# Seven block products in place of eight in the second half of a feed-forward

## The diff under test

In blocks 1 to 6 of the second and third run, the second half too is done with seven block products in place of eight. The 2x2 blocks are the two halves of the block's rows of D_FF (tile j = 0, 1) by the two halves of the output columns on the weight side, and the two token groups on the activation side. Each of the seven products has four output tiles, each a PSUM group of 2 x 3 matmuls. VectorE adds each to one of seven sums (three of them in the new `e167`, four in `y`), and in block 7 these are merged into `y` and scaled by the gate on ScalarE. The sums of activations (S1 to S4) are made by VectorE, with high parts by ScalarE. The sums of weights, for both halves, are made once in the first run, stored to DRAM (`tu_d`, `td_d`) and loaded by the later runs, which now load each weight slot by itself into a ring of six raw slots.

```diff
+            SEVEN = [b >= BLKS and 0 < b % BLKS < BLKS - 1 for b in range(NB_ALL)]
+            DOWN_SLOTS = [14 if x else KT for x in SEVEN]
+            DOWN_GROUPS = [28 if x else DN for x in SEVEN]
+            LOWS = [14 if x else 8 for x in SEVEN]
...
+            RAW = 6
+            DOWN_OPS = (("A11", None, 1), ("S3", 2, 7), ("A22", 3, 4), ("S1", 0, 5), ("S2", 1, 6), ("A12", None, 2), ("S4", None, 3))
+            OPS_READY = (2, 4, 7, 10, 12, 12, 14)
...
+                    def load_slot(s):
...
+                        if s - S_OWN >= RAW:
+                            sp.wait_ge(w_lod, s - RAW + 1)
...
+                        if n is not None:
+                            sp.dma_start(dst, td_d[blk - 1, q, :, TD_PLACE[n]]).then_inc(raw_in[r], 16)
...
+                            if SEVEN[b] and j == 1:
+                                seven_low_part(b, 1)
+                                seven_sum(b, 0)
+                                seven_sum(b, 1)
...
+                        if SEVEN[b]:
+                            seven_sum(b, 2)
+                            seven_sum(b, 3)
+                            accumulate_seven(b, 0)
+                            seven_sum(b, 4)
+                            seven_sum(b, 5)
+                            accumulate_seven(b, 1)
+                            seven_low_part(b, 7)
+                            accumulate_seven(b, 2)
+                            seven_low_part(b, 8)
+                            seven_low_part(b, 9)
+                            accumulate_seven(b, 3)
+                            seven_sum(b, 6)
+                            seven_sum(b, 7)
+                            accumulate_seven(b, 4)
+                            accumulate_seven(b, 5)
+                            seven_low_part(b, 10)
+                            accumulate_seven(b, 6)
+                            seven_low_part(b, 11)
+                            for d in range(7, 11):
+                                accumulate_seven(b, d)
...
+                    def accumulate_seven(b, d):
...
+                        dst = product_sum(n, w)[:, k]
+                        if blk == 1 and n in (1, 6, 7):
+                            v.tensor_copy(dst, src).then_inc(y_d, 1)
+                        else:
+                            v.tensor_tensor(dst, src, dst, ALU.add).then_inc(y_d, 1)
...
+                        if SEVEN[b]:
+                            for i, (name, _, _) in enumerate(DOWN_OPS):
+                                pe.wait_ge(alo_d, LOW0[b] + OPS_READY[i])
+                                for k in range(4):
+                                    s = SLOT0[b] + up_slots(b) + 2 * i + k // 2
+                                    g = group_down(b, 4 * i + k)
+                                    pe.wait_ge(w_lod, s + 1)
+                                    bank_free(pe, g - 6)
+                                    for h in range(2):
+                                        mm = three(u_ps[g % 6][:, 0:w], s, 2 * h + k % 2, operand(a_hi, s_hi, name, h, w),
+                                                   operand(a_lo, s_lo, name, h, w), h == 0, h == 1)
+                                    mm.then_inc(u_pe, 1)
```

More of the change, by code:

```diff
@@ L2663, in build @@
             w_ld, h_in = ff_w_ld, ff_h_in
+            ss_d, cm_d, gt_d, fx_d = sm("ss_d"), sm("cm_d"), sm("gt_d"), sm("fx_d")
+            td_in, td_s, td_out, tu_out = sm("td_in"), sm("td_s"), sm("td_out"), sm("tu_out")
+            raw_in = [sm(f"raw_in{i}") for i in range(RAW)]
             x1_in = [sm(f"x1_in{i}") for i in range(4)]
@@ L2741, in slot_source @@
                 b, i = locate(s)
+                if b >= BLKS:
+                    r = (s - S_OWN) % RAW
+                    eng.wait_ge(raw_in[r], 16 * sum(raw_loads(n) for n in range(S_OWN + r, s + 1, RAW)))
+                    return flat_glu[:, r * 512:(r + 1) * 512]
                 if i < up_slots(b):
@@ L2769, in a_place, with raw_loads, z_of, z_free @@
                 return f, slice(c * w, (c + 1) * w), w
+            def raw_loads(s):
+                b, i = locate(s)
+                return 1 if i < up_slots(b) or SEVEN[b] else 2
+            def z_of(b, j):
+                return zz if SEVEN[b] and j else z
+            def z_free(b, j, t):
+                return LOW0[b] + (t + 1 if j and not SEVEN[b] else 0)
+            def low_number(b, j, t):
+                return LOW0[b] + 4 * j + t
+            def operand(tiles, sums, name, h, w):
+                if name in ("S1", "S2"):
+                    return sums[:, (2 if name == "S2" else 0) + h, 0:w]
+                f, c = {"A11": (2 * h, 0), "S4": (2 * h, 0), "S3": (2 * h, 1), "A12": (2 * h + 1, 0), "A22": (2 * h + 1, 1)}[name]
+                return tiles[:, f, c * w:(c + 1) * w]
+            def seven_low(b, n):
+                return (("A11", 0), ("A11", 1), ("S3", 0), ("S3", 1), ("A12", 0), ("A22", 1), ("A22", 0), ("A12", 1),
+                        ("S1", 1), ("S1", 0), ("S2", 1), ("S2", 0), ("S4", 0), ("S4", 1))[n]
+            def seven_source(name, h):
+                if name in ("A11", "S3", "S2"):
+                    return (z[0], z[3])[h]
+                if name in ("A12", "S4"):
+                    return (zz[0], zz[3])[h]
+                if name == "A22":
+                    return (zz[2], zz[1])[h]
+                return (z[2], z[1])[h]
+            def product_sum(n, w):
+                if n in (1, 6, 7):
+                    return e167[:, {1: 0, 6: 1, 7: 2}[n], :, 0:w]
+                half, c = {2: (0, 0), 3: (1, 0), 4: (0, 1), 5: (1, 1)}[n]
+                return y[:, 4 * half:4 * half + 4, c * w:(c + 1) * w]
             HG = 10
@@ new lines, in down_rows, with load_sums @@
+                    def down_rows(blk, j, half, q):
+                        cols = slice(half * 512 + q * 256, half * 512 + (q + 1) * 256)
+                        return I["w_ff2"][0].rearrange("(h b j p) c -> b j p h c", h=2, j=2, p=P)[blk, j][:, :, cols]
+                    def load_sums(blk, q):
+                        n = 2 * (blk - 1) + q
+                        if n:
+                            sp.wait_ge(td_out, 16 * n)
+                        else:
+                            h_taken(sp, 0, 8)
+                            h_taken(sp, 0, 9)
+                        for i, (j, half) in enumerate(((0, 0), (0, 1), (1, 0), (1, 1))):
+                            sp.dma_start(td[:, i].rearrange("p (h c) -> p h c", h=2), down_rows(blk, j, half, q)).then_inc(td_in, 16)
@@ new lines, in next_part @@
+                    def next_part():
+                        if (part := next(parts, None)) is not None:
+                            copy_part(sp, part)
+                    for U in range(2, BLKS * 4):
+                        blk, t = divmod(U, 4)
+                        load_unit(U)
+                        if not (blk < 2 or blk == 2 and t == 0):
+                            next_part()
+                            if blk in (3, 4):
+                                next_part()
+                        if U == 2:
+                            load_h(0, 6)
+                        if U == 3:
+                            load_h(0, 7)
+                        if blk == 1 and t == 1:
+                            load_h(0, 8)
+                            load_h(0, 9)
+                            store_up(1, 0)
+                        if blk > 1 and t == 1:
+                            if blk < BLKS:
+                                store_sums(blk - 1, 0)
+                            store_up(blk, 0)
+                            load_sums(blk - 1, 1)
+                            store_sums(blk - 1, 1)
+                        if blk > 0 and t == 2:
+                            store_up(blk, 1)
+                        if 0 < blk < BLKS - 1 and t == 3:
+                            load_sums(blk, 0)
+                        if blk == 4 and t == 0:
+                            load_x1(0)
+                            load_x1(1)
+                        if blk == BLKS - 1 and t == 2:
+                            sp.wait_ge(td_out, 16 * 2 * (BLKS - 2))
+                            load_h(1, 0)
+                            load_h(1, 1)
@@ L2872, in _ @@
+                    for s in range(S_OWN, NSLOT):
+                        b, i = locate(s)
                         run, blk = divmod(b, BLKS)
                         last = (run - 1) * TR
[L2874 to L2878, removed]
@@ L2879, in _ @@
-                        if blk == 0 and t == 1:
+                        if s == S_OWN + 8:
+                            sp.wait_ge(tu_out, 16 * 2 * (BLKS - 1))
+                        load_slot(s)
+                        if blk and i % 6 == 3:
+                            next_part()
+                        if blk == 0 and i == 5:
                             load_h(run, 2)
                             load_h(run, 3)
-                        if blk == 0 and t == 2:
+                            if run > 1:
```

(95 more changed lines are left out.)

203 lines of the change are left out of this document (165 added, 38 removed).

## The program it belongs to

```python
h2 = rms_norm(x, norm2_g) * (1 + sc2) + sh2
x = x + g2 * (jnp.square(jax.nn.relu(h2 @ w_ff1)) @ w_ff2)
```

## Baseline

| what | value |
|---|---|
| median of 3 runs | 2664.82 us |
| the profiled execution, its own time | 2662.4 us |
| its span in the trace | 2660.6 us |
| TensorE (PE) busy | 2565.5 us, 96% |
| VectorE (DVE) busy | 1733.6 us, 65% |
| ScalarE (ACT) busy | 1200.6 us, 45% |
| GpSimd (POOL) busy | 1127.5 us, 42% |
| GpSimd's low part of a weight slot, mean | 1354 ns |
| mean granted clock of TensorE | 0.986 |

### One profiled run, no edit

How to read it: one execution, slowest core, us unless ns; L and a number is a source line. 1 busy time by engine, 2 the same in 40 slices (tenths; PEclk the granted TensorE clock), 3 DMA queues, 4 the chain that set the end, 5 groups by cost and what they waited for, 6 DMA issues and landing times.

```text
span 2660.6 us, 45779 instructions
## 1 busy us (share of the span) xinstructions
PE 2565.5 (96%) x16346; PEld 2277.8 (86%) x16346; DVE 1733.6 (65%) x3960; ACT 1200.6 (45%) x3015; POOL 1127.5 (42%) x774
## 2 busy tenths in 40 slices
PE   6999989998999889998999999999999999999998
PEld 3778857886777548887999999999999999999998
DVE  4268889987999557875755555565555557555555
ACT  4343313558888435655343333434433343443332
POOL 0000000008998025565454545545544454555553
PEclk9999999998999999999999999999999999999999
DMA  7866525834444985654334333442434245244222
GB/s 294 283 210 235 206 104 191 281 127 129 140 140 154 343 294 167 218 171 132 97 119 151 134 117 119 151 144 93 165 140 139 96 137 164 92 154 163 80 64 84
DMA packets 309615, 427.04 MB, mean 161 GB/s; under 512 B 23098, under 2 KB 238886, under 8 KB 302854
## 3 DMA queue, kind: packets, MB, share of 16 engines
q1 hardware_dynamic: 287514, 374.69, 42.3%
q0 software_dynamic: 4272, 39.19, 4.1%
q10 hardware_dynamic: 17604, 10.24, 1.3%
HBM read 351.63 MB, written 144.55 MB: 186 GB/s over the span
## 4 chain that ended last, share of the span: by engine, by line
PE 48%; DVE 2%; issue 1%; DMA 1%; SPq 0%; POOL 0%; ACT 0%; DVEq 0%; POOLq 0%; ACTq 0%
PE ff_u_ps L3278 11%; PE ff_u_ps L3280 11%; PE ff_u_ps L3279 11%; PE opening_ps L3278 5%; PE opening_ps L3280 5%; PE opening_ps L3279 5%; DMA gluT<-h_d 1%; PE ff_out_ps L3273 0%; DVE ff_wT L3135 0%; DVE ff_h_hi L3103 0%; DVE ff_h_lo L3106 0%; SPq L2847 0%; POOL ff_w_lo L2927 0%; DVE ff_wT L3094 0%; DVE gluT L3160 0%
## 5 line engine op out<-in xcount | busy, mean ns | idle before, releaser
L2927 POOL TENSOR_TENSOR ff_w_lo<-gluT,ff_w_hi 128x512 fp32r<-128x512 f32 x293 | 395.0, 1354 | 342.9 <-ACT ff_w_hi L2975 342.7
L2975 ACT ACTIVATE ff_w_hi<-gluT 128x512 fp32r<-128x512 f32 x293 | 181.7, 626 | 255.3 <-PE ff_u_ps L3280 159.3
L3278 PE MATMUL ff_u_ps<-ff_a_hi,ff_w_hi 128*128 128x352 f32 (+1 forms) x880 | 283.3, 322 | 7.9 <-DVE ff_y L3176 6.0
L2927 POOL TENSOR_TENSOR ff_w_lo<-ff_wT,ff_w_hi 128x512 fp32r<-128x512 f32 x144 | 194.1, 1349 | 226.4 <-ACT ff_w_hi L2975 165.6
L3279 PE MATMUL ff_u_ps<-ff_a_lo,ff_w_hi 128*128 128x352 f32 (+1 forms) x880 | 283.0, 322 | 0.0
L3280 PE MATMUL ff_u_ps<-ff_a_hi,ff_w_lo 128*128 128x352 f32 (+1 forms) x880 | 282.7, 321 | 0.0
L3178 DVE SCALAR_TENSOR_TENSOR ff_y<-ff_u_ps,modT,ff_y 128x352 f32<-128x352 f32 (+2 forms) x224 | 125.6, 570 | 213.0 <-PE ff_u_ps L3280 212.8
L2975 ACT ACTIVATE ff_w_hi<-ff_wT 128x512 fp32r<-128x512 f32 x144 | 90.6, 632 | 275.2 <-PE ff_u_ps L3280 131.7
L1755 ACT ACTIVATE pa_score<-pa_score,pa_stat 128x256 f32<-128x256 f32 (+1 forms) x384 | 172.3, 451 | 31.5 <-DVE pa_stat L1697 29.2
L3278 PEld LDWEIGHTS ff_u_ps<-ff_a_hi,ff_w_hi 128*128 128x128 f32 x880 | 166.5, 189 | 9.5 <-DVE ff_y L3176 6.8
L3278 PE MATMUL ff_u_ps<-ff_h_hi,ff_w_hi 128*128 128x352 f32 (+1 forms) x524 | 168.8, 322 | 3.2 <-issue 1.6
(11 more groups left out here) (491 smaller groups left out, 7364.1 us busy)
## 6 DMA issues: line engine op xcount, KB each, us to landing
gluT<-in_w_ff_dram SPq DMA_DIRECT2D x192, 512.0 KB, 5.0
out_new_k_sample_dram<-in_cache_k_dram SPq DMA_DIRECT2D x40, 511.0 KB, 6.3
out_new_v_sample_dram<-in_cache_v_dram SPq DMA_DIRECT2D x40, 511.0 KB, 6.1
dwq<-in_w_ada_dram SPq DMA_DIRECT2D x32, 512.0 KB, 8.8
gluT<-in_cache_k_dram SPq DMA_DIRECT2D x16, 1024.0 KB, 9.4
gluT<-h_d SPq DMA_DIRECT2D x80, 176.0 KB, 4.8
accs<-acc_d SPq DMA_DIRECT2D x16, 768.0 KB, 8.5
out_new_k_sample_dram<-in_cache_k_dram POOLq DMA_DIRECT2D x3, 4088.0 KB, 16.7
```

Of the source, the lines that this page charges most:

```text
L2927: pool.tensor_tensor(slot_view(w_lo, s), src, slot_view(w_hi, s).bitcast(F32), ALU.subtract).then_inc(w_lod, 1)
L2975: act.activation(slot_view(w_hi, s), src, ACT.Copy).then_inc(w_hid, 1)
L3278: pe.matmul(out, w_hi[s % WR][:, w], hi, start=first, stop=False, skip_group_check=more)
```

## Timing with the edit

The kernel now needs 1.6% more time.

The changed kernel takes 2711.82 us (median of 4 runs, 2706.1 to 2714.1), against 2666.62 us of the kernel before on the same chip: a ratio of 1.0165, 95% interval 1.0147 to 1.0184. The change makes it slower by 45 us. The profiled execution has a span of 2712.1 us, 51.5 us more than the 2660.6 of before.

The account below looks back on a forecast made before the run. The prediction took TensorE to bound the kernel where the change acts: 2664.8 - 45 (matmuls) + 29 (late evictions) + 2 (merges) = 2651, set to 2649 us as weight sums no longer hold VectorE; range 2632 to 2670.

Parts of the forecast that it names:

- TensorE bounds the later runs, and 288 matmuls are worth 45 us: Later two feed-forward runs: TensorE busy 59.91 and 59.67 of 60 us; twelve changed blocks drop 288 matmuls, saving 45 us.
- Evictions stay cheap, at 0.53 to 0.58 us: VectorE in changed blocks: each eviction of PSUM costs 0.53 to 0.58 us, with 28 a block in place of 16.
- Each changed block gives back about 2.4 us, 29 in all, by evictions that come too late: Behind the first half: eighth bank free at 14.9 us, wanted at 12.5, so 2.4 us lost a block, 29 in all.
- The price of 0.75 us for an SBUF operation: VectorE behind a changed block's first half: eleven SBUF-only operations among the first eight evictions, taken at 0.75 us each.
- the eighth eviction: Behind the first half: 11 x 0.75 + 8 x 0.53 = 12.5 us, starting 2.4 us late, frees this bank at 14.9.
- Nothing was set down for TensorE's clock: Changed second halves: the prediction has no term for a lower TensorE clock.
- Merging the seven sums may cost 1 us apiece, 2 us in all: Last block of the second and third run: merging the seven sums may cost 1 us apiece, entered as 2 us.
- No cost at the openings of the runs: Plain blocks that open the second and third run: the prediction has no term for them.
- The first run was taken as free: First run of the feed-forward, where the weight sums are made and stored: the prediction has no term for it.
- Weight sums no longer hold VectorE at the start of a block: Start of changed blocks: weight sums become loads and no longer hold VectorE, which moves the forecast from 2651 to 2649 us.
- The way to the other side that the prediction named: Changed blocks: SBUF operations collide with GpSimd more often, 1.0 us each; 5 us lost a block, 60 in all, 2680 us.

## Looking back

### Why the prediction was wrong

The main cause of the measured outcome: in the twelve changed second halves TensorE waits for PSUM banks that VectorE does not evict in time, and this, with the lower clock behind the waits, loses 60 us where the removed matmuls save 45. VectorE stands ahead of its evictions with sums and low parts whose two operands both lie in SBUF, and these are drawn out by GpSimd's subtraction running beside them. With only those operations of VectorE cut to 16 columns in ten of the twelve blocks, the kernel took 2661.4 us in place of 2711.8; with only GpSimd's subtraction cut to 32 of 512 columns there, and VectorE's work whole, 2659.9. In both, TensorE waits for no eviction in the ten second halves. Another 35 us were lost where runs meet, 23 of them because the residual rows, to which the feed-forward's result is added, were loaded too late.

- *TensorE bounds the later runs, and 288 matmuls are worth 45 us.* Right. With VectorE's operations made short, and so the waits taken away, a changed second half takes 26.86 us in the second run and 25.81 in the third; twelve of them 316.0 us, against 361.5 before: 45.5 us.
- *Evictions stay cheap, at 0.53 to 0.58 us.* Right: 513 to 517 ns.
- *Each changed block gives back about 2.4 us, 29 in all, by evictions that come too late.* The mechanism was right, the size wrong: this is the step that failed first. The twelve halves take 375.8 us, 59.8 more than the 316.0 without waits, 5.0 us a block. The price of 0.75 us for an SBUF operation (one with all operands in SBUF) was set below the means of before (886 and 778 ns). In one block, behind its first half, from 1948.44 us to the start of the fourth eviction at 1956.31, VectorE did seven of them and three evictions of 0.43 us from start to start: (7.87 - 1.29) / 7 = 0.94 us each. And the prediction looked at the wrong bank: it priced the eighth eviction, for which the fourteenth of a half's 28 PSUM groups waits, but TensorE waited at the tenth and the eleventh group (in the third run at the seventh and ninth too) and never at the fourteenth. By the prediction's own prices the fourth eviction, for which the tenth group waits, ends at 2.4 + 7 x 0.75 + 4 x 0.53 = 9.8 us, where TensorE wants its bank at 9 x 0.96 = 8.6; in the trace it ended at 10.6.
- *Nothing was set down for TensorE's clock.* A changed half that was at full clock throughout, with stops of 1.82 and 0.72 us, took 30.2 us; another, with a stop of 1.81 us, then matmuls 0.29 us apart in place of 0.17, and a second stop of 0.51 us among them, took 31.2 us with a mean granted clock of 0.95. Taking the two halves at full clock (30.18 us in the second run, 30.28 in the third) for all twelve gives 362.8 us, so by this estimate about 13 of the 60 us are the clock's and 47 the waits'.
- *Merging the seven sums may cost 1 us apiece, 2 us in all.* Too small, as far as the merges are the reason: the two blocks that merge took 126.0 us in place of 114.7. One merge is an operation of VectorE over 1408 columns and lasts 1.6 to 2.6 us, and there are seven in each of the two blocks. In the second half of the first of these blocks TensorE waited 2.3 us for VectorE's low parts, and its mean granted clock was 0.95. No run left the merges out, so that they cause all 11.3 us is argued and not shown.
- *No cost at the openings of the runs.* This term was missing: the first halves of the two blocks that open the second and third run took 94.4 us in place of 71.1. VectorE waited up to 7.0 us for the residual rows, because their loads stand in the transfer queue behind weight slots that have to come free first; with these loads, and the stores ahead of them, moved up by three slots alone the kernel took 2688.4 us, 23.4 less than the changed kernel.
- *The first run was taken as free.* In sum it was: 486.3 us in place of 487.2. In its blocks 1 to 7, 5.1 us were lost: VectorE waits about 6 us a block for the weights whose sums it has to make (34.5 us in six waits), and TensorE waits up to 1.6 us, 6.4 in six waits, in first halves for VectorE. Its block 0 gained 6.0 us: there TensorE's longest wait fell from 4.8 to 1.3 us and its granted clock was 1.00 in place of 0.91 in the second half. Another 7.6 us were lost ahead of the feed-forward, which starts at 1233.6 us in place of 1226.0; why is not shown. The four kernels of the experiments, whose code ahead of it is that of the changed kernel, start it between 1229.4 and 1234.2 us.
- *Weight sums no longer hold VectorE at the start of a block.* Right in sign for the sum: the first halves of the changed blocks gained 3.5 us. Five of the twelve became 0.4 us longer, and no run isolates the reason.

The way to the other side that the prediction named, SBUF operations at 1.0 us each and 60 us lost in the blocks, comes near to what happened in the blocks: 0.94 us each and 59.8 us. That the two sums agree is in part luck, since about 13 us of the measured one are the clock's, which this way did not price either. It forecast 2680 us; from the profiled execution of before, 2660.6 - 45.5 + 59.8 comes to 2675, and the 34.6 us of the openings and merges and the 7.6 ahead of the feed-forward, less 5.2 gained elsewhere, make up the rest to 2712.

The Trainium skill, page "SBUF — State Buffer", section "Who interferes with whom", says that a VectorE instruction with two SBUF inputs contends with a GpSimd instruction that reads SBUF, one of the two being blocked until the other has finished, and that one with a single SBUF input outside some fast modes does not. The traces agree: groups of low parts with two SBUF inputs took 826 to 1647 ns beside GpSimd's full work and 518 to 545 ns beside its small one, while evictions, which have one input in PSUM, stayed at 513 to 523 ns in both. The ReLU, which has one input, in SBUF, was drawn out as well (741 ns against 344 for one of its groups); whether it ran in one of those modes no run here shows.

### What to carry to other kernels

A product saved on TensorE is worth its time only if the engine that evicts PSUM has room for what replaces it, counted up to the bank at which the ring closes and not over the whole block: VectorE was busy for 26.1 of the 31.1 us of a changed half, and TensorE still waited. Price an operation with two SBUF operands by its length beside GpSimd (here 0.94 us on average behind a first half, 0.83 to 1.65 in groups of low parts, not 0.51), and put evictions ahead of such work where the dependencies allow. When loads are cut into smaller pieces, look again at where rare transfers stand in the same queue: three slots too late cost 23 us here.

### What the runs showed of the hardware

The wait of a VectorE operation that meets GpSimd does not shrink with the operation. With VectorE's sums cut to 16 columns, the timeline shows, for VectorE and for GpSimd's subtraction that had started before:

```profile
1937.05 1.64 POOL L3105 TENSOR_TENSOR ff_w_lo<-gluT,ff_w_hi 128x512 fp32r<-128x512 f32 x1
...
1937.47 1.34 DVE L3377 TENSOR_TENSOR gluT<-gluT,ff_zz 128x16 f32<-128x16 f32 x2
1938.74 0.51 DVE L3411 TENSOR_TENSOR ff_e<-opening_ps,ff_e 128x352 f32<-128x352 f32 x1
1939.17 0.15 DVE L3377 TENSOR_TENSOR ff_z<-ff_zz,ff_z 128x16 f32<-128x16 f32 x1
```

The same 16 columns take 0.15 us alone, and 1.34 us for two where one has to wait: the pair ends 0.12 us behind GpSimd's subtraction. The same pair at 352 columns took 2.06 us in the changed kernel; the 0.72 us between are what two such operations differ by alone (0.51 us each against 0.15).

TensorE's granted clock, which the kernel before holds at 1.00 (2.4 GHz) through the windows of the second run's blocks, fell to the half level (1.2 GHz) in ten of the twelve changed second halves. In one such half, which begins at 1946.2 us, it fell at 1957.8, 0.8 us after TensorE had gone on from a single stop of 1.81 us and before the next one, and was back at 1961.2 us; in another half stops of 1.82 and 0.72 us left it at 1.00. With the evictions moved ahead in VectorE's program the longest stop of these halves was 1.0 us, and the clock stayed at 1.00 in all twelve.
